# Two multiplications by the sine table of a state-space scan, moved from VectorE to GpSimd

## Chip, cores and metric

The kernel runs on one core of a Trainium2 chip. The metric is the time of one execution in microseconds of device time; the median over the runs is quoted. Engines are named as in the profile: PE (TensorE), DVE (VectorE), ACT (ScalarE), POOL (GpSimd), SP (which issues the loads here).

## What is computed

The program is a two-layer model on 4096 tokens of width 1024: a state-space mixer (S5), a short convolution, and after each of them a mixture of experts. The change is in the scan of the state-space mixer, which is this part of the reference, for 64 groups of 16 channels with 64 complex states each:

```python
def chunk_step(carry, u_blk):
    h_re, h_im = carry
    bu_re = jnp.einsum('btgk,gpk->btgp', u_blk, bb_re)
    bu_im = jnp.einsum('btgk,gpk->btgp', u_blk, bb_im)
    A_re, A_im, S_re, S_im = lax.associative_scan(
        _complex_affine_combine, (a_re, a_im, bu_re, bu_im), axis=1)
    st_re = S_re + A_re * h_re[:, None] - A_im * h_im[:, None]
    st_im = S_im + A_re * h_im[:, None] + A_im * h_re[:, None]
    y = (jnp.einsum('btgp,gkp->btgk', st_re, cr)
         - jnp.einsum('btgp,gkp->btgk', st_im, ci))
    return (st_re[:, -1], st_im[:, -1]), y
```

## The kernel before

The function `ssm_scan` cuts the sequence into 128 chunks of 32 steps and takes the 64 groups in 16 batches of four. In every batch each chunk's input is turned into one complex contribution per state (V, in PSUM as `pV`, real parts on partitions 0 to 63, imaginary parts on 64 to 127). The contributions are unwound by an angle, so that the recurrence over chunks has a real factor only, run through a real scan, and wound back to the state before each chunk. An unwinding is a complex multiplication by cos and sin: one product with the cosine table, one product of the half-swapped copy (`vs` or `gs_`, made by ACT) with the sine table, and their sum or difference. Both tables of a batch lie in `rot[s]`, s being the batch's parity.

For each batch DVE and POOL also build two tables of powers per group: `O` (33 by 16 values, powers times C) and `pt` (32 by 16, powers times B). Each table is the sum of a first product, which DVE makes (L917 and L904), and a second product, which POOL makes into a buffer of its own (`t2o`, L872, and `t2p`, L863); DVE adds the two (L924 and L911).

The engines are five instruction streams written out by hand and joined by semaphores alone. Call the batch B.

- PE: `states(B)` transposes the inputs and the `pt` tables and makes V; `response(B)` (L1139) makes the impulse response from `O`, so it waits for the four finished tables `O` of B; then `inside` (L1149) and `carry` (L1155) make the outputs of batch B-1.
- DVE, `prepare(B)`: `table_o` for groups 0 and 1, then 2 and 3; `table_p` of batch B+1 for groups 0 and 1; `out_k` (L931, L933: the response out of PSUM, after PE's `response(B)`); `unwound(B)` (L941 times sine, L942 times cosine, L944 sum, L948 the scan of four groups); `table_p` of B+1 for groups 2 and 3; `wound(B)` (L956 times cosine, L958 times sine, L960 difference).
- ACT: copies out of PSUM, `swap_v` (L1014, as soon as V is there), `swap_g` (L1021, after the scan), and the GELU of the outputs (L1028).
- POOL: L872 and L863 for the tables to come, each released by DVE's addition that frees its buffer.

Of the kernel before, what the change touches and what calls it, by code (L numbers as in the profile page):

```python
# [27 lines left out]
ALU = mybir.AluOpType  # L28
# [3 lines left out]
P = 128  # L32
# [9 lines left out]
BG = 4  # L42
# [24 lines left out]
def at(i, s, d=0, slots=2):  # L67

    return i + (s + d) // slots, (s + d) % slots
# [682 lines left out]
def ssm_scan(core, ident, tab, u_stage, u_halves, u_dram, rot_dram, y_dram, k_dram, partial, mod_dram):  # L752
# [17 lines left out]
    rot_ld, v_psum, v_swapped = core.sem("s_rot_loaded", 2), core.sem("s_v_in_psum"), core.sem("s_v_swapped")  # L770
    w_step, w_ready, g_ready = core.sem("s_w_step"), core.sem("s_w_ready"), core.sem("s_g_ready")
    g_swapped, x_step, before = core.sem("s_g_swapped"), core.sem("s_before_step"), core.sem("s_before_ready")
    y_psum, y_out, y_st = core.sem("s_y_in_psum"), core.sem("s_y_out"), core.sem("s_y_stored", 2)
    ones_set, sum_ld, sum_psum, sum_out, sumT_psum, sumT_out, sum_st = \
        (core.sem(f"s_sum_{n}") for n in ("ones", "loaded", "in_psum", "out", "turned", "turned_out", "stored"))
# [2 lines left out]
    with ExitStack() as ctx:  # L778
# [10 lines left out]
        rot = core.sbs(ctx, "s_rot", 2, [P, 2, BG, P])  # L789
        vs, w, g_, gs_ = (core.sb(ctx, f"s_{n}", [P, BG, P]) for n in ("v_swap", "w", "g", "g_swap"))  # L790
# [12 lines left out]
        def number(i, s, g):  # L803

            return (2 * i + s) * BG + g
# [49 lines left out]

        @block.gpsimd
        def _(pool):
            def term_p(i, s):
                for g in range(BG):
                    n = number(i, s, g)  # L860
                    gs = bass.ds(n, 1)
                    pool.wait_ge(p_ready, n + 1)
                    pool.tensor_tensor(t2p[g][:], tab.b2[:, gs, :].broadcast_to([P, L, CH]),  # L863
                                       tab.pi[:, gs, 0:L].squeeze(1).unsqueeze(2).broadcast_to([P, L, CH]), ALU.mult) \
                        .then_inc(p_term, 1)

            def term_o(i, s):
                for g in range(BG):
                    n = number(i, s, g)
                    gs = bass.ds(n, 1)  # L870
                    pool.wait_ge(o_ready, n + 1)
                    pool.tensor_tensor(t2o[g][:], tab.c2[:, gs, :].broadcast_to([P, L + 1, CH]),  # L872
                                       tab.pi[:, gs, :].squeeze(1).unsqueeze(2).broadcast_to([P, L + 1, CH]), ALU.mult) \
                        .then_inc(o_term, 1)

            pool.memset(pad[:], 0.0).then_inc(zeroed, 1)
            for g in range(BG):
                pool.memset(z[g][:], 0.0).then_inc(zeroed, 1)
            pool.memset(diag[:], 0.0).then_inc(zeroed, 1)
            pool.memset(ones[:], 1.0).then_inc(ones_set, 1)  # L880
            term_o(0, 0)
            term_p(0, 0)
            term_p(0, 1)

            def body(i, first, last):
                for s in range(2):
                    if not (last and s == 1):
                        term_o(*at(i, s, 1))
                    if not last:
                        term_p(i + 1, s)  # L890
            pairs(pool, NB // 2, body)

        @block.vector
        def _(dve):
            dve.sem_inc(p_ready, BG)
            dve.sem_inc(o_ready, BG)
            dve.sem_inc(before, 2)
            dve.sem_inc(w_ready, 2)

            def table_p(i, s, gs):  # L900
                for g in gs:
                    n = number(i, s, g)
                    dve.wait_ge(p_psum, n + 1)
                    dve.tensor_tensor(pt[g][:], tab.b1[:, bass.ds(n, 1), :].broadcast_to([P, L, CH]),  # L904
                                      tab.pr[:, bass.ds(n, 1), 0:L].squeeze(1).unsqueeze(2).broadcast_to([P, L, CH]), ALU.mult) \
                       .then_inc(p_half, 1)
                for g in gs:
                    n = number(i, s, g)
                    dve.wait_ge(p_half, n + 1)
                    dve.wait_ge(p_term, n + 1)  # L910
                    dve.tensor_tensor(pt[g][:], pt[g][:], t2p[g][:], ALU.add).then_inc(p_ready, 1)  # L911

            def table_o(i, s, gs):
                for g in gs:
                    n = number(i, s, g)
                    dve.wait_ge(y_psum, n + 1)
                    dve.tensor_tensor(O[s][g][:], tab.c1[:, bass.ds(n, 1), :].broadcast_to([P, L + 1, CH]),  # L917
                                      tab.pr[:, bass.ds(n, 1), :].squeeze(1).unsqueeze(2).broadcast_to([P, L + 1, CH]), ALU.mult) \
                       .then_inc(o_half, 1)
                for g in gs:  # L920
                    n = number(i, s, g)
                    dve.wait_ge(o_half, n + 1)
                    dve.wait_ge(o_term, n + 1)
                    dve.tensor_tensor(O[s][g][:], O[s][g][:], t2o[g][:], ALU.add).then_inc(o_ready, 1)  # L924

            def out_k(i, s):
                b = 2 * i + s
                dve.wait_ge(k_psum, b + 1)
                dve.wait_ge(diag_set, BG)
                dve.wait_ge(k_st[s], 16 * i)  # L930
                dve.scalar_tensor_tensor(out=ks[s][:, 0:CH], in0=diag[:], scalar=tab.skip[:, bass.ds(b, 1)],  # L931
                                         in1=pK[:, 0:CH], op0=ALU.mult, op1=ALU.add)
                dve.tensor_copy(ks[s][:, CH:], pK[:, CH:]).then_inc(k_out, 1)  # L933

            def unwound(i, s):

                b = 2 * i + s
                cos, sin = rot[s][:, 0], rot[s][:, 1]
                dve.wait_ge(v_swapped, 2 * b + 2)
                dve.wait_ge(rot_ld[s], 16 * i + 16)  # L940
                dve.tensor_tensor(vs[:], vs[:], sin, ALU.mult).then_inc(w_step, 1)  # L941
                dve.tensor_tensor(w[:], pV[s][:], cos, ALU.mult).then_inc(w_step, 1)  # L942
                dve.wait_ge(w_step, 2 * b + 2)
                dve.tensor_tensor(w[:], w[:], vs[:], ALU.add).then_inc(w_ready, 1)  # L944
                dve.wait_ge(w_ready, b + 3)
                for g in range(BG):
                    n = number(i, s, g)
                    dve.tensor_tensor_scan(g_[:, g, :], tab.rad[:, bass.ds(n, 1)].broadcast_to([P, P]), w[:, g, :], 0.0,  # L948
                                           ALU.mult, ALU.add).then_inc(g_ready, 1)

            def wound(i, s):

                b = 2 * i + s
                cos, sin = (rot[s][:, h, :, 0:P - 1] for h in range(2))
                dve.wait_ge(g_ready, BG * b + BG)
                dve.tensor_tensor(sx[s][:, :, 1:], g_[:, :, 0:P - 1], cos, ALU.mult).then_inc(x_step, 1)  # L956
                dve.wait_ge(g_swapped, 2 * b + 2)
                dve.tensor_tensor(gs_[:, :, 0:P - 1], gs_[:, :, 0:P - 1], sin, ALU.mult).then_inc(x_step, 1)  # L958
                dve.wait_ge(x_step, 2 * b + 2)
                dve.tensor_tensor(sx[s][:, :, 1:], sx[s][:, :, 1:], gs_[:, :, 0:P - 1], ALU.subtract).then_inc(before, 1)  # L960

            def prepare(i, s, first, more):
                ii, ss = at(i, s, 1)
                table_o(i, s, (0, 1))
                table_o(i, s, (2, 3))
                if first:
                    table_p(i, s, (0, 1))
                elif more:
                    table_p(ii, ss, (0, 1))
                out_k(i, s)  # L970
                if first:
                    table_p(i, s, (2, 3))
                    table_p(ii, ss, (0, 1))
                unwound(i, s)
                if more:
                    table_p(ii, ss, (2, 3))
                wound(i, s)

            for s in range(2):
                dve.memset(sx[s][:, :, 0:1], 0.0).then_inc(start, 1)  # L980
            dve.wait_ge(start, 2)
            prepare(0, 0, True, True)

            def body(i, first, last):
                for s in range(2):
                    if not (last and s == 1):
                        prepare(*at(i, s, 1), False, not last)
            pairs(dve, NB // 2, body)
# [1692 lines left out]
```

## Time and profile before

| | |
|---|---|
| median of 3 runs | 6389.26 us (6386.25 to 6392.2) |
| time of the profiled execution | 6387.28 us |
| its span, first to last instruction | 6385.6 us |
| granted TensorE clock, mean | 0.97 |
| the scan within the span | about 499 to 871 us |

The span is the profile's own; the time of the same execution holds 1.7 us more around it. A row of the timeline gives the start and the duration of a run of like instructions on one engine; consecutive instructions of one engine overlap by about 0.08 us in the records, so prices below go from start to start.

### The profile page before, as it was taken

How to read it: one execution, taken by the hardware profiler on the slowest of the kernel's cores; microseconds unless marked ns; L12 is line 12 of the kernel's file. 1: busy time of each engine (PE TensorE's matmuls, PEld its weight loads, DVE VectorE, ACT ScalarE, POOL GpSimd, SP SyncE). 2: the span in 40 equal slices, each digit the busy share in tenths (PEclk: the TensorE clock that was granted, in tenths of full speed). 3: DMA queues.
4: the chain of work that ended last, by engine and by line, in shares of the span. 5: the costliest groups of instructions: out<-in, count | busy, mean ns of one | idle time of the engine just before them, and what ended most of it. 6: DMA issues, size and time to landing. Idle time of an engine off the chain costs nothing. (4 is left out here: it accounts for less than half of the span.)

```text
span 6385.6 us, 84348 instructions
## 1 busy us (share of the span) xinstructions
PE 5999.9 (94%) x28942; PEld 4901.0 (77%) x28943; DVE 3413.6 (53%) x4936; ACT 1964.2 (31%) x3104; POOL 1818.0 (28%) x1598
## 2 busy tenths in 40 slices
PE   7798989999799999999979999999996999999993
PEld 5676668888678888888868888887885888888882
DVE  5679954544555545555434322224776454556554
ACT  2113432222244434434335100001113333444433
POOL 6886538840012223222210000000000222223222
PEclk9998999999899999999989999999998999999996
DMA  4545564432247666767555534443444665777766
GB/s 134 163 155 176 179 202 150 145 123 79 112 152 217 204 177 204 217 204 217 152 160 184 197 146 168 160 150 125 153 158 149 177 190 165 218 217 242 217 192 250
DMA packets 527653, 1114.30 MB, mean 175 GB/s; under 512 B 47966, under 2 KB 121790, under 8 KB 526474
## 3 DMA queue, kind: packets, MB, share of 16 engines
q1 hardware_dynamic: 411392, 821.84, 37.2%
q0 software_dynamic: 77536, 272.55, 16.7%
q10 hardware_dynamic: 38570, 17.88, 1.0%
q8 instruction: 94, 1.54, 0.1%
q14 instruction: 61, 0.49, 0.0%
HBM read 841.47 MB, written 270.16 MB: 174 GB/s over the span
## 5 line engine op out<-in xcount | busy, mean ns | idle before, releaser
L2131 DVE SCALAR_TENSOR_TENSOR m_o<-m_pO,m_weight_of,m_gate 128x512 f32<-128x512 f32 x320 | 238.8, 749 | 725.8 <-PE m_pO L1879 463.2
L2098 DVE TENSOR_TENSOR m_w_lo<-m_w_raw,m_w_hi 128x1024 fp32r<-128x1024 f32 x512 | 597.2, 1220 | 0.1
L1787 POOL COPY m_gather_now<-m_gather_of 128x1 int32 (+1 forms) x164 | 186.7, 1139 | 1263.5 <-DMA x<-m_o,m_scatter_now 913.6
L139 PE MATMUL m_pA<-m_w_lo,m_xT_hi 128*128 128x512 f32 x1280 | 516.7, 404 | 6.7 <-DVE m_xT_lo L2109 6.7
L1875 PE MATMUL m_pO<-m_w_lo,m_hT_hi 128*128 128x512 f32 x1280 | 512.8, 401 | 0.5 <-ACT m_hT_hi L1939 0.5
L1922 ACT ACTIVATE m_w_hi<-m_w_raw 128x1024 fp32r<-128x1024 f32 x512 | 505.4, 1053 | 0.0
L141 PE MATMUL m_pA<-m_w_hi,m_xT_hi 128*128 128x512 f32 x1280 | 502.6, 393 | 0.0
L1934 ACT ACTIVATE m_xT_hi<-m_pX 128x512 fp32r<-128x512 f32 x320 | 191.5, 599 | 1002.2 <-PE m_pB L141 993.9
L140 PE MATMUL m_pA<-m_w_hi,m_xT_lo 128*128 128x512 f32 x1280 | 499.8, 390 | 0.0
L1875 PE MATMUL m_pO<-m_w_hi,m_hT_hi 128*128 128x512 f32 x1280 | 498.9, 390 | 0.0
L139 PE MATMUL m_pB<-m_w_lo,m_xT_hi 128*128 128x512 f32 x1280 | 498.1, 389 | 0.0
L141 PE MATMUL m_pB<-m_w_hi,m_xT_hi 128*128 128x512 f32 x1280 | 498.0, 389 | 0.0
L140 PE MATMUL m_pB<-m_w_hi,m_xT_lo 128*128 128x512 f32 x1280 | 497.9, 389 | 0.0
L139 PE MATMUL glu_pM<-glu_w_lo,glu_sT_hi 128*128 128x512 f32 x1024 | 409.3, 400 | 1.7 <-DVE glu_w_lo L1465 1.7
L140 PE MATMUL glu_pM<-glu_w_hi,glu_sT_lo 128*128 128x512 f32 x1024 | 401.1, 392 | 0.0
L141 PE MATMUL glu_pM<-glu_w_hi,glu_sT_hi 128*128 128x512 f32 x1024 | 400.2, 391 | 0.0
L2104 DVE TENSOR_TENSOR m_w_lo<-m_w_raw,m_w_hi 128x1024 fp32r<-128x1024 f32 x256 | 306.5, 1219 | 75.3 <-issue 64.6
L1879 PE MATMUL m_pO<-m_w_hi,m_hT_lo 128*128 128x512 f32 x1280 | 342.1, 389 | 0.0
L2109 DVE TENSOR_TENSOR m_xT_lo<-m_pX,m_xT_hi 128x512 fp32r<-128x512 f32 x320 | 220.3, 689 | 202.2 <-ACT m_xT_hi L1934 202.2
L2499 POOL DMA_DIRECT2D zT<-conv_z x62 | 33.7, 543 | 1031.3 <-DVE conv_z L2542 1015.1
L1790 POOL DMA_INDIRECT m_rows<-hn,m_gather_now x164 | 277.6, 1693 | 140.8 <-POOL m_gather_now L1787 132.9
L1928 ACT ACTIVATE m_w_hi<-m_w_raw 128x1024 fp32r<-128x1024 f32 x256 | 256.6, 1052 | 190.6 <-PE m_pO L1879 188.3
(496 smaller groups left out, 13592.2 us busy)
## 6 DMA issues: line engine op xcount, KB each, us to landing
m_w_raw<-in_moe_w_dram SPq DMA_DIRECT2D x384, 1024.0 KB, 7.3
conv_x_hi<-hT_hi SPq DMA_DIRECT2D x24, 2048.0 KB, 8.6
conv_x_lo<-hT_lo SPq DMA_DIRECT2D x24, 2048.0 KB, 13.3
glu_ada<-in_ada_w_dram POOLq DMA_DIRECT2D x96, 256.0 KB
a_x<-in_x_dram SPq DMA_DIRECT2D x32, 512.0 KB, 3.6
a_ada<-in_ada_w_dram POOLq DMA_DIRECT2D x64, 256.0 KB, 3.1
s_u<-u SPq DMA_DIRECT2D x64, 256.0 KB, 2.8
s_r<-k SPq DMA_DIRECT2D x64, 256.0 KB
```

The lines of the kernel that those rows point to most:

```text
L139: pe.matmul(out, lh, rl, start=start, stop=False)
L140: pe.matmul(out, ll, rh, start=False, stop=False)
L141: return pe.matmul(out, lh, rh, start=False, stop=stop)
L1790: pool.indirect_dma_start(xg[:], None, hn_dram, bass.IndirectOffsetOnAxis(ap=gx[:, 0:1], axis=0)) \
L1875: pe.matmul(pO[:, n, :], hT_hi[:, k, :], w[:, n, k, :], start=k == 0 and w is w2_low, stop=False)
L1879: last = pe.matmul(pO[:, n, :], hT_lo[:, k, :], w2_high[:, n, k, :], start=False, stop=k == KF - 1)
L1922: act.activation(W13[s][2][:, m, k:k + 2, :], W13[s][0][:, m, k:k + 2, :], ACT.Copy).then_inc(w13_hi, 1)
L1928: act.activation(w2_high[:, n, k:k + 2, :], w2_raw[:, n, k:k + 2, :], ACT.Copy).then_inc(w2_hi, 1)
L2098: tt(W13[s][1][:, m, k:k + 2, :], W13[s][0][:, m, k:k + 2, :], W13[s][2][:, m, k:k + 2, :].bitcast(F32), ALU.subtract).then_inc(w13_lo, 1)
L2104: tt(w2_low[:, n, k:k + 2, :], w2_raw[:, n, k:k + 2, :], w2_high[:, n, k:k + 2, :].bitcast(F32), ALU.subtract).then_inc(w2_lo, 1)
L2109: tt(xT_lo[:, 4 * q:4 * q + 4, :], pX[:, 4 * q:4 * q + 4, :], xT_hi[:, 4 * q:4 * q + 4, :].bitcast(F32), ALU.subtract).then_inc(xt_lo, 1)
L2131: dve.scalar_tensor_tensor(out=ob[:, n, :], in0=pO[:, n, :], scalar=wslot[:, bass.ds(tile_, 1)], in1=gate2[:, n, :], op0=ALU.mult, op1=ALU ...
```

## The change

The two products with the sine table leave DVE's `unwound` and `wound` and are made by POOL. POOL's order becomes, for batch B: its four terms of `O` of B, its terms of `pt` of B+1 for groups 0 and 1, the product of the swapped V with the sine, the terms of `pt` of B+1 for groups 2 and 3, the product of the swapped scan with the sine. Before it was: four terms of `O` of B+1 and four terms of `pt` of B+2, all ahead of need. DVE waits for two new semaphores, ahead of the sum and of the difference.

```diff
+    v_sin, g_sin = core.sem("s_v_times_sin"), core.sem("s_g_times_sin")
...
         def _(pool):
-            def term_p(i, s):
-                for g in range(BG):
+            def times_sin_v(i, s):
+                pool.wait_ge(v_swapped, 2 * (2 * i + s) + 2)
+                pool.wait_ge(rot_ld[s], 16 * i + 16)
+                pool.tensor_tensor(vs[:], vs[:], rot[s][:, 1], ALU.mult).then_inc(v_sin, 1)
+
+            def times_sin_g(i, s):
+                pool.wait_ge(g_swapped, 2 * (2 * i + s) + 2)
+                pool.tensor_tensor(gs_[:, :, 0:P - 1], gs_[:, :, 0:P - 1], rot[s][:, 1, :, 0:P - 1], ALU.mult).then_inc(g_sin, 1)
+
+            def term_p(i, s, gs):
+                for g in gs:
...
+            def prepare(i, s, more):
+                ii, ss = at(i, s, 1)
+                term_o(i, s)
+                if more:
+                    term_p(ii, ss, (0, 1))
+                times_sin_v(i, s)
+                if more:
+                    term_p(ii, ss, (2, 3))
+                times_sin_g(i, s)
+
             term_o(0, 0)
-            term_p(0, 0)
-            term_p(0, 1)
+            term_p(0, 0, range(BG))
+            term_p(0, 1, (0, 1))
+            times_sin_v(0, 0)
+            term_p(0, 1, (2, 3))
+            times_sin_g(0, 0)
 
             def body(i, first, last):
                 for s in range(2):
                     if not (last and s == 1):
-                        term_o(*at(i, s, 1))
-                    if not last:
-                        term_p(i + 1, s)
+                        prepare(*at(i, s, 1), not last)
...
             def unwound(i, s):
...
-                dve.tensor_tensor(vs[:], vs[:], sin, ALU.mult).then_inc(w_step, 1)
                 dve.tensor_tensor(w[:], pV[s][:], cos, ALU.mult).then_inc(w_step, 1)
-                dve.wait_ge(w_step, 2 * b + 2)
+                dve.wait_ge(w_step, b + 1)
+                dve.wait_ge(v_sin, b + 1)
...
             def wound(i, s):
...
-                dve.wait_ge(g_swapped, 2 * b + 2)
-                dve.tensor_tensor(gs_[:, :, 0:P - 1], gs_[:, :, 0:P - 1], sin, ALU.mult).then_inc(x_step, 1)
-                dve.wait_ge(x_step, 2 * b + 2)
+                dve.wait_ge(x_step, b + 1)
+                dve.wait_ge(g_sin, b + 1)
```

## Rows read from the trace of the kernel before

**Rows 1.** Windows, one stretch: length, then busy time (and instructions) of PE, weight load, DVE, ACT, POOL; granted clock, DMA share, GB/s.

```profile
660.00:680.00 20.00, 19.75 (x111) 13.71 (x110) 19.79 (x27) 8.39 (x19) 12.20 (x8) 1.00 0.76 232
```

**Rows 2.** Waits from 560 to 800 us: who waited for whom, total, times, longest.

```profile
POOL s_t2p L863 <- DVE s_pt L911: 59.3, 22, 4.1
...
PEld s_pY L1149 <- ACT s_stage L1028: 6.1, 10, 0.8
```

**Rows 3.** Timeline of DVE, one batch in the steady part: start, duration, line, tiles.

```profile
662.62 2.18 DVE L917 TENSOR_TENSOR s_o<-bc,pow 128x528 f32 x2
...
665.96 3.10 DVE L917 TENSOR_TENSOR s_o<-bc,pow 128x528 f32 x2
...
675.13 0.81 DVE L941 TENSOR_TENSOR s_v_swap<-s_v_swap,s_rot 128x512 f32<-128x512 f32 x1
...
682.54 1.43 DVE L960 TENSOR_TENSOR s_before<-s_before,s_g_swap 128x508 f32<-128x508 f32 x1
683.89 2.18 DVE L917 TENSOR_TENSOR s_o<-bc,pow 128x528 f32 x2
```

**Rows 4.** Timeline of POOL over the same batch; in brackets its idle time before.

```profile
665.58 2.91 POOL L872 TENSOR_TENSOR s_t2o<-bc,pow 128x528 f32 x2 [1.96 <-DVE s_o L924]
...
674.09 2.77 POOL L863 TENSOR_TENSOR s_t2p<-bc,pow 128x512 f32 x2 [1.35 <-DVE s_pt L911]
680.91 3.97 POOL L863 TENSOR_TENSOR s_t2p<-bc,pow 128x512 f32 x2 [4.05 <-DVE s_pt L911]
```

**Rows 5.** Timeline of DVE at the scan's end; POOL's last instruction starts at 820.1.

```profile
817.85 1.31 DVE L924 TENSOR_TENSOR s_o<-s_o,s_t2o 128x528 f32<-128x528 f32 x2
...
823.27 0.22 DVE L931 SCALAR_TENSOR_TENSOR s_k<-s_diag,skip,s_pK 128x16 f32<-128x16 f32 x1
...
824.00 0.67 DVE L941 TENSOR_TENSOR s_v_swap<-s_v_swap,s_rot 128x512 f32<-128x512 f32 x1
824.60 0.68 DVE L942 TENSOR_TENSOR s_w<-s_pV,s_rot 128x512 f32<-128x512 f32 x1
...
827.43 1.27 DVE L904 TENSOR_TENSOR s_pt<-bc,pow 128x512 f32 x2
...
829.82 0.68 DVE L956 TENSOR_TENSOR s_before<-s_g,s_rot 128x508 f32<-128x508 f32 x1
830.41 0.69 DVE L958 TENSOR_TENSOR s_g_swap<-s_g_swap,s_rot 128x508 f32<-128x508 f32 x1
...
831.74 1.32 DVE L917 TENSOR_TENSOR s_o<-bc,pow 128x528 f32<-128x528 f32 x2
...
835.45 1.32 DVE L924 TENSOR_TENSOR s_o<-s_o,s_t2o 128x528 f32<-128x528 f32 x2
```

**Rows 6.** Timeline of PE at the scan's end.

```profile
819.55 1.07 PE L1139 MATMUL s_pK<-s_o,s_z 128*32 128x512 f32 x8
...
838.59 2.12 PE L1120 MATMUL s_pV<-s_uT,s_p 128*128 128x128 f32 x16
840.64 1.06 PE L1139 MATMUL s_pK<-s_o,s_z 128*32 128x512 f32 x8
```

**Rows 7.** Timeline of DVE at the scan's start.

```profile
501.90 3.08 DVE L924 TENSOR_TENSOR s_o<-s_o,s_t2o 128x528 f32<-128x528 f32 x2
...
510.84 2.14 DVE L904 TENSOR_TENSOR s_pt<-bc,pow 128x512 f32<-128x512 f32 x2
...
541.62 1.31 DVE L924 TENSOR_TENSOR s_o<-s_o,s_t2o 128x528 f32<-128x528 f32 x2
```

**Rows 8.** Timeline of POOL, same stretch.

```profile
505.88 5.95 POOL L863 TENSOR_TENSOR s_t2p<-bc,pow 128x512 f32<-128x512 f32 x4
```

**Rows 9.** Timeline of ACT, same stretch.

```profile
531.58 1.28 ACT L1021 ACTIVATE s_g_swap<-s_g 64x512 f32<-64x512 f32 x2
...
542.11 1.21 ACT L1014 ACTIVATE s_v_swap<-s_pV 64x512 f32<-64x512 f32 x2 [1.21 <-PE s_pV L1120]
```

**Rows 10.** Instructions of line L217 (another phase): duration in ns, least/median/most.

```profile
L217 POOL TENSOR_TENSOR glu_ada_sum<-glu_ada,glu_ada_sum x84: 1276/1289/1737, 927.7 to 1355.3; 128x512 f32<-128x512 f32 x84
```

More of the change, by code:

```diff
@@ L937, in unwound @@
                 b = 2 * i + s
-                cos, sin = rot[s][:, 0], rot[s][:, 1]
+                cos = rot[s][:, 0]
                 dve.wait_ge(v_swapped, 2 * b + 2)
                 dve.wait_ge(rot_ld[s], 16 * i + 16)
-                dve.tensor_tensor(vs[:], vs[:], sin, ALU.mult).then_inc(w_step, 1)
                 dve.tensor_tensor(w[:], pV[s][:], cos, ALU.mult).then_inc(w_step, 1)
-                dve.wait_ge(w_step, 2 * b + 2)
+                dve.wait_ge(w_step, b + 1)
+                dve.wait_ge(v_sin, b + 1)
                 dve.tensor_tensor(w[:], w[:], vs[:], ALU.add).then_inc(w_ready, 1)
@@ L953, in wound @@
                 b = 2 * i + s
-                cos, sin = (rot[s][:, h, :, 0:P - 1] for h in range(2))
+                cos = rot[s][:, 0, :, 0:P - 1]
                 dve.wait_ge(g_ready, BG * b + BG)
                 dve.tensor_tensor(sx[s][:, :, 1:], g_[:, :, 0:P - 1], cos, ALU.mult).then_inc(x_step, 1)
-                dve.wait_ge(g_swapped, 2 * b + 2)
-                dve.tensor_tensor(gs_[:, :, 0:P - 1], gs_[:, :, 0:P - 1], sin, ALU.mult).then_inc(x_step, 1)
-                dve.wait_ge(x_step, 2 * b + 2)
+                dve.wait_ge(x_step, b + 1)
+                dve.wait_ge(g_sin, b + 1)
                 dve.tensor_tensor(sx[s][:, :, 1:], sx[s][:, :, 1:], gs_[:, :, 0:P - 1], ALU.subtract).then_inc(before, 1)
```

## The prediction

> **What bounds the kernel now.** The table of windows comes first: in the steady part of the scan DVE is busy 19.79 of 20 us and PE 19.75 [rows 1], so both are nearly full, at a granted clock of 1.00. The list of waits tells them apart: between 560 and 800 us no row has DVE waiting for anyone, POOL waits for DVE, and PE's weight loads wait for an ACT copy 10 times, 6.1 us in all [rows 2]. The timeline of DVE then gives the period: the first table instruction of a batch starts at 662.62 and of the next at 683.89, 21.27 us [rows 3]. PE alone needs 21.09 us from `response(14)` to `response(15)`, with the tables long finished [rows 6]. DVE sets the pace; PE follows 0.18 us below it. So a gain on DVE can be worth 0.18 us a batch and no more, while a loss counts in full.
>
> Why DVE is full shows where POOL has stopped. From 823.27 on, with POOL done, the same instructions take: `out_k` to `wound` 8.47 us (823.27 to 831.74), `table_o` 4.95 (831.74 to 835.45 and two more of 0.62), a half of `table_p` 2.39 (827.43 to 829.82) [rows 5]. A batch has one more such half: 15.81 us. The other 5.46 us of the 21.27 appear only beside POOL.
>
> The price of that is read where both engines have no gap. From 501.90 to 510.84 DVE starts six instructions, 1.49 us each [rows 7], and POOL's take 5.95 us for four, 1.49 each [rows 8]: one for one. Undisturbed, DVE's are 0.62 apart [rows 5]. So one POOL product holds up one DVE instruction by 0.87 us. The steady part repeats it: two L917 take 3.10 beside two POOL products and L960 1.43 in place of about 0.69 [rows 3, 4, 5]; the two L904 that follow the second pair of `t2o` are drawn out in the same way. Six of POOL's eight products a batch at 0.87 make 5.22 of the 5.46. The last two (674.09, [rows 4]) cost only the other 0.24: they lie over `out_k` and L942, whose operands come from PSUM, and L941 between these grows just from 0.67 to 0.81 [rows 3, 5].
>
> The Trainium skill bears on this (SBUF — State Buffer, Who interferes with whom): a VectorE instruction with two SBUF inputs and a GpSimd instruction that reads SBUF exclude each other, the later one blocked for the whole of the earlier. The exclusion is what the rows show, its length not: by the page's "whole instruction" a product of 1.39 us (half of 2.77, [rows 4]) would cost 1.39 and not 0.87, and ten of them 13.9 us a batch. By this estimate the sum below would be 5.2 us a batch larger and the time near 6485.
>
> **The change on DVE.** L941 and L958 go: 0.60 us (824.00 to 824.60) and 0.59 (829.82 to 830.41) [rows 5]. Their semaphore pauses stay, since L944 and L960 still wait for the product before them. A batch of DVE without POOL falls from 15.81 to 14.62 us.
>
> **The change on POOL.** Eight products a batch become ten. The trace has no sine product on POOL; the nearest is L217, two full 128x512 SBUF operands, 1.28 us at its least [rows 10], against 1.39 for a table term. Below, it costs DVE nothing, if it falls on PSUM instructions as the pair at 674.09 did; above, 1.28, if the whole product blocks. I take 0.87, as for the six products it most resembles. The question is then how many of the ten find DVE on PSUM instructions.
>
> POOL's order answers it. The V product starts as soon as V is swapped. PE finishes V just where its `response` would start (838.59 plus 2.12, against 840.64) [rows 6]; ACT swaps in 1.21 [rows 9], and another 0.1 goes for two hand-overs. Before, `response(14)` started 0.4 after the tables were done (817.85 plus 1.31, against 819.55) [rows 5, 6]. With a period T, V is early by T less 21.09, so the product starts 0.4 + 1.3 - (T - 21.09) after DVE's last L924. At T = 21.09 that is 1.7 us: the product and the two terms behind it would reach into `out_k`, which follows at 2.4. At T = 22.4 it is 0.4 and at 23.3 it is -0.5: all three fall on the L904 and L911 of `table_p`, each two-input, and are over before `out_k`. The slower DVE goes, the less is hidden; the first batch starts on the slow side (below). The G product starts 1.4 us after the scan (ACT's swap of 1.28 [rows 9] and 0.1) and falls on L911 or L956. Then POOL has six products without a gap (four terms of `O`, two of `pt`), as buffers and inputs are free: all six lie on L960 and `table_o`, before the sum that makes `O` ready. None of the ten is hidden:
>
> T = 14.62 + 10 x 0.87 = 23.32 us, against 21.27 before.
>
> **The new waits on POOL.** Behind the V product stand the terms of `pt` for groups 2 and 3; done at about -0.5 + 3 x 1.49 = 4.0 after the tables, wanted after a blocked half of `table_p`, `out_k`, the scan and two L904, at about 9. Behind the G product stand the terms of `O`: the first is wanted after two L917, 3 us later, and takes 1.49. DVE itself waits for the G product: done at 1.4 + 1.5 = 2.9 after the scan, wanted after a half of `table_p` with one blocking and L956, 2.39 + 0.87 + 0.7 = 4.0. Cover 1.1 us; without it, DVE idles for the difference. SP issues nothing new, and POOL issues no DMA in the scan.
>
> **Start and end.** In the first batch ACT's swap of G ends at 531.58 + 1.28 = 532.86, held by other work [rows 9]. POOL's product ends at about 534.2, L960 runs to 534.9, then `table_o(1)` takes 4.95 + 6 x 0.87 = 10.2 us: ready at 545.1, against 541.62 + 1.31 = 542.93 [rows 7]. That is +2.2 us; before, its terms were made ahead. By then V of batch 1 has long been swapped (543.32, [rows 9]), so its product meets two-input work at once. From `O` of batch 1 to that of batch 14 are 13 periods: before 276.2 us (to 819.16 [rows 5], 21.25 each), now 13 x 23.32 = 303.2, +26.9. Last, `response(15)`: before 840.64 - 819.16 = 21.5 after the tables of 14; now POOL has eight products in that stretch, 14.62 + 8 x 0.87 + 0.4 = 22.0: +0.5. From there on PE and the loads behind `out_k` set the end, as before.
>
> Sum: 2.2 + 26.9 + 0.5 = 29.6 us. On the profiled execution's own 6387.28 that makes 6416.9; this execution lies 1.98 us below the median of the runs shown, so I predict 6417.
>
> **The rivals.** A measurement of this kernel tells about 0.2%, 12.8 us.
>
> - Hidden, not slower: POOL's three products after the swap stay over `out_k` and L942, and the arbitration favours DVE elsewhere, so that DVE's batch fits under PE's 21.09. For it: the pair at 674.09 was nearly free, and 14.62 + 0.24 + 6 x 0.87 is only 20.1. Against it: six products stand over `table_o` in any order, and two more must be free beside the pair. It decides at 6.5 us a batch, all that POOL may cost. Time: 14 periods gain 0.17 (2.4 us) and the start about 0.9: 6384. Chance 0.05, most of it without a measurable difference.
> - Two of ten hidden, as before: T = 14.62 + 8 x 0.87 + 0.24 = 21.8, 13 x 0.57 + 2.7 = 10 us: 6397. One hidden: T = 22.45, +18 us: 6406. For them: the order of two requests within 0.1 us decides who is first. Against: the start of the V product moves earlier as T grows. Chances 0.10 and 0.17.
> - Late G product: POOL loses the port to a DVE run without a gap, as at 680.91, where two terms took 3.97 and not 2.77 [rows 4]. The product then ends 1.2 us later, and the cover of 1.1 is gone; or a sine product blocks for its full 1.28. Up to 0.4 us per product more, 0.8 a batch: +10 us, 6427. Chance 0.08.
> - The forecast, ten at 0.87: 6417, with plus or minus 5 for a price known to 0.03. Chance 0.60.
>
> **How the numbers follow.** Slower by over 0.2% (above 6402): forecast, late product and one hidden, 0.85. Within 0.2%: two hidden and most of the free case, 0.13. Faster: 0.02, since PE's floor leaves 3 us. For 8 in 10 I leave out the free case, the two hidden and the end of the late case: 6402 to 6426.
>
> **What would show it.** Right: a batch on DVE of 23 us; L904 of groups 0 and 1 and L911 with them at 1.5 us, L917 and L924 of all groups mostly at 1.5; POOL's idle time as two waits a batch, for ACT's two swaps; PE idle about 2 us ahead of `response`, released by L924. Wrong: a period near 21.1 with DVE waiting; POOL products still over `out_k`; or DVE idle ahead of L944 or L960, which would mean that the wait and not the port costs. The forecast fails if the price of a POOL product depends on its operands, which no row shows for the sine table.

## The result and the profile after

The changed kernel takes 6419.6 us (median of 5 runs, 6416.01 to 6423.33) against 6389.26 us: ratio 1.0047, interval 1.0033 to 1.0062, so 30 us slower. The forecast was 6417.

The lines have moved in the changed kernel. On DVE, L938 and L945 are `table_o` (L917, L924 before), L925 and L932 `table_p` (L904, L911), L952 and L954 `out_k`, L962 and L965 `unwound`, L969 the scan, L977 and L980 `wound`. On POOL, L882 and L873 are the table terms, L862 the V product, L866 the G product.

The windows, each of one batch of the changed kernel (columns as in [rows 1]):

```profile
660.20:684.00 23.80, 21.16 (x116) 14.21 (x112) 22.40 (x27) 9.26 (x20) 15.80 (x11) 1.00 0.47 143
684.00:707.80 23.80, 21.16 (x116) 14.21 (x112) 22.41 (x27) 9.26 (x20) 15.79 (x11) 1.00 0.58 187
```

A batch lasts 23.8 us where it lasted 21.27 [rows 3]. PE has 2.6 us without work in it at an unchanged clock of 1.00, POOL works 15.8 us, DVE is busy for 22.4 and now has a gap of its own. The waits from 560 to 800 us name it, beside the rows of [rows 2]:

```profile
POOL s_g_swap L866 <- ACT s_g_swap L1041: 53.5, 10, 6.1
...
POOL s_v_swap L862 <- ACT s_v_swap L1034: 25.7, 10, 5.2
PEld s_pK L1159 <- issue: 17.1, 9, 2.2
...
DVE s_before L980 <- POOL s_g_swap L866: 11.0, 9, 1.2
...
DVE s_w L965 <- POOL s_v_swap L862: 0.2, 1, 0.2
```

DVE waits for the G product 1.2 us in nine of the ten batches of this stretch, and practically never for the V product. PE stands about 2 us ahead of its response L1159; the profile names no releaser there, but in the batch below the response starts at 683.02, 0.1 us after the last L945 has ended. Two timelines show one batch, the answer to [rows 3] and [rows 4]; first DVE:

```profile
670.18 0.68 DVE L977 TENSOR_TENSOR s_before<-s_g,s_rot 128x508 f32<-128x508 f32 x1
672.09 1.48 DVE L980 TENSOR_TENSOR s_before<-s_before,s_g_swap 128x508 f32<-128x508 f32 x1 [1.22 <-POOL s_g_swap L866]
673.50 3.09 DVE L938 TENSOR_TENSOR s_o<-bc,pow 128x528 f32 x2
676.51 3.07 DVE L945 TENSOR_TENSOR s_o<-s_o,s_t2o 128x528 f32<-128x528 f32 x2
679.50 2.18 DVE L938 TENSOR_TENSOR s_o<-bc,pow 128x528 f32 x2
681.61 1.31 DVE L945 TENSOR_TENSOR s_o<-s_o,s_t2o 128x528 f32<-128x528 f32 x2
682.84 3.23 DVE L925 TENSOR_TENSOR s_pt<-bc,pow 128x512 f32 x2
686.00 2.14 DVE L932 TENSOR_TENSOR s_pt<-s_pt,s_t2p 128x512 f32<-128x512 f32 x2
688.06 0.22 DVE L952 SCALAR_TENSOR_TENSOR s_k<-s_diag,skip,s_pK 128x16 f32<-128x16 f32 x1
688.21 0.66 DVE L954 COPY s_k<-s_pK 128x496 f32<-128x496 f32 x1
```

and POOL:

```profile
669.27 2.72 POOL L866 TENSOR_TENSOR s_g_swap<-s_g_swap,s_rot 128x508 f32<-128x508 f32 x1 [6.10 <-ACT s_g_swap L1041]
671.95 5.58 POOL L882 TENSOR_TENSOR s_t2o<-bc,pow 128x528 f32 x4
677.50 3.00 POOL L873 TENSOR_TENSOR s_t2p<-bc,pow 128x512 f32 x2
682.40 1.66 POOL L862 TENSOR_TENSOR s_v_swap<-s_v_swap,s_rot 128x512 f32<-128x512 f32 x1 [1.90 <-ACT s_v_swap L1034]
684.02 2.97 POOL L873 TENSOR_TENSOR s_t2p<-bc,pow 128x512 f32 x2
```

The six products from 671.95 lie on L980, the first pair of L938, the first pair of L945 and one more L938: six instructions of about 1.5 us. The V product and the two terms behind it lie on both L925 and one L932, and are over at 686.99, ahead of `out_k` at 688.06; no POOL product covers a PSUM instruction any more. The G product starts at 669.27 and should take some 1.3 us (the last one, at 878.14, takes 1.26), but takes 2.72: DVE runs without a gap until L977 ends at 670.86, and only then does the product get through, while DVE waits for it.

From these rows the period is worked out again: 14.62 of undisturbed DVE, eight instructions held up by 0.87, one by the V product (the L925 pair takes 3.23, where the pairs beside two table terms take 3.07 and 3.09: 0.87 and 0.15 more, so 1.0), and 1.2 of waiting for G: 14.62 + 6.96 + 1.0 + 1.2 = 23.8, as seen.

### The profile page after: what moved, and what is told of

It is laid out like the page before. It is cut to its first block and busy times, and to the rows that moved or that the text cites. A ratio compares the mean times of both kernels' runs of the same rounds, so it can differ in the third digit from the quotient of the medians.

```text
span 6414.4 us, 84408 instructions
## 1 busy us (share of the span) xinstructions
PE 6004.4 (94%) x28942; PEld 4904.1 (76%) x28943; DVE 3428.9 (53%) x4904; ACT 1962.4 (31%) x3104; POOL 1865.2 (29%) x1630
```

## The experiments

Two theories stand against each other. A *period* is the time from one batch to the next. **Port:** a POOL product that reads SBUF holds up one DVE instruction with two SBUF inputs, and that price, times ten, is the loss. **Waiting:** what costs is that DVE, POOL and ACT now hand work to each other, so that DVE waits for the sine products. Periods below are DVE's.

| run | median us | ratio to the kernel before | period, us |
|---|---|---|---|
| changed kernel | 6419.6 | 1.0047 (1.0033 to 1.0062) | 23.81 |
| `e1_v_only` | 6412.2 | 1.0037 (1.0022 to 1.0051) | 23.19 |
| `e2_g_only` | 6412.7 | 1.0042 (1.0027 to 1.0056) | 23.33, some 21.88 |
| `e3_order_only` | 6399.6 | 1.0017 (1.0007 to 1.0027) | 21.27, later 22.72 |
| `e4_v_twice` | 6438.6 | 1.0079 (1.0062 to 1.0096) | 24.88 |
| `e5_memset` | 6389.6 | 1.0003 (0.9994 to 1.0013) | 21.09 |
| `e6_all_on_dve` | 6381.2 | 0.9991 (0.9982 to 1.0000) | 21.09 |
| `e7_pair_on_pool` | 6385.6 | 0.9996 (0.9987 to 1.0005) | 21.09 |
| `e8_sines_alone` | 6380.8 | 0.9989 (0.9979 to 0.9998) | 21.09 |

The kernel before measured 6387.7 and 6388.2 us beside these two groups of four.

**One product at a time.** In the first run `wound` is as before, in the second `unwound`, and POOL keeps the wait at that place without the product:

```diff
 # e1_v_only
-                pool.tensor_tensor(gs_[:, :, 0:P - 1], gs_[:, :, 0:P - 1], rot[s][:, 1, :, 0:P - 1], ALU.mult).then_inc(g_sin, 1)
...
+                dve.tensor_tensor(gs_[:, :, 0:P - 1], gs_[:, :, 0:P - 1], sin, ALU.mult).then_inc(x_step, 1)
...
 # e2_g_only
-                pool.tensor_tensor(vs[:], vs[:], rot[s][:, 1], ALU.mult).then_inc(v_sin, 1)
...
+                dve.tensor_tensor(vs[:], vs[:], sin, ALU.mult).then_inc(w_step, 1)
```

> Only the V product with the sine is made by POOL; the G product is DVE's again, POOL only waits where it made it. Port theory (each POOL product of SBUF operands holds up one two-input DVE instruction by 0.87 us): nine POOL products and 15.21 us of DVE make 15.21 + 9 x 0.87 = 23.0 us a batch, 6409 us in all. Rival, the cost is the waiting for POOL's sine products: only the wait for the G product was seen (1.2 us a batch), so it goes and DVE gets 0.6 back: 23.81 - 1.2 + 0.6 = 23.2. The two do not differ here; the run is read together with the next one.

> Only the G product with the sine is made by POOL; the V product is DVE's again. Port theory: one blocked instruction less (0.87 to 1.1) and 0.6 of DVE more, 23.81 - 1.0 + 0.6 = 23.4 us a batch, about 6414 us. Rival (waiting): the wait for G stays at 1.2 us and DVE has 0.6 more, 24.4 us a batch, about 6427 us.

With V alone the batch settles at 23.19, which tells the theories no better apart than expected; with G alone it settles at 23.33 (every third batch up to the tenth at 21.88). This second figure is the port theory's 23.4 and not the 24.4 of mere waiting, although DVE still waits 1.2 us for G: taking the V product off POOL gives DVE back more than the 0.6 that it costs DVE to make it. So the wait is there, but does not make the whole loss. Either product alone is already most of the loss, which neither theory had said outright; the next run shows why.

**The order alone.** Both products are DVE's again, on the lines of the kernel before; POOL keeps its new order and its two waits.

```diff
             def times_sin_v(i, s):
                 pool.wait_ge(v_swapped, 2 * (2 * i + s) + 2)
                 pool.wait_ge(rot_ld[s], 16 * i + 16)
-                pool.tensor_tensor(vs[:], vs[:], rot[s][:, 1], ALU.mult).then_inc(v_sin, 1)
...
             def times_sin_g(i, s):
                 pool.wait_ge(g_swapped, 2 * (2 * i + s) + 2)
-                pool.tensor_tensor(gs_[:, :, 0:P - 1], gs_[:, :, 0:P - 1], rot[s][:, 1, :, 0:P - 1], ALU.mult).then_inc(g_sin, 1)
...
```

> Both sine products are DVE's again, but POOL keeps the new order of its table terms, with its waits for the two swaps and no product behind them. Port theory: the pair of terms that was hidden behind PSUM instructions now falls on table work: 15.81 + 8 x 0.87 = 22.8 us a batch, about 6409 us, so that three quarters of the loss come from the order. Rival (the two sine products and the waits for them are the cost): 21.3 us a batch and 6389 us.

The time that the port theory gave is missed by 9 us and the rival's by 11, since this kernel takes two courses in one execution: a shorter one of 21.27 us a batch up to the tables of batch 9, a longer one of 22.72 from those of batch 10 on, close to each theory's figure in turn. The timelines on either side of the step, DVE and POOL in batch 8, then in batch 9:

```profile
699.35 1.28 DVE L930 TENSOR_TENSOR s_pt<-s_pt,s_t2p 128x512 f32<-128x512 f32 x2
...
699.82 3.18 POOL L871 TENSOR_TENSOR s_t2p<-bc,pow 128x512 f32 x2 [4.03 <-ACT s_v_swap L1033]
...
720.61 2.15 DVE L930 TENSOR_TENSOR s_pt<-s_pt,s_t2p 128x512 f32<-128x512 f32 x2
...
721.09 2.58 POOL L871 TENSOR_TENSOR s_t2p<-bc,pow 128x512 f32 x2 [4.03 <-ACT s_v_swap L1033]
```

POOL's pair starts 0.47 us after the first L930 in one and 0.48 in the other. At 0.47 DVE's second L930 still goes first (1.28 for two) and POOL's pair is drawn out to 3.18 and falls on `out_k` and the lines behind; at 0.48 POOL goes first and L930 takes 2.15, 0.87 more. From there the period is longer, V comes earlier against DVE's tables (the pair starts 0.23 us ahead of the first L930 in batch 10 and 1.7 ahead from batch 11 on), and the pair stays on two-input work. In batches 3 to 8 the pair came later than the first L930 by 1.36, 0.97, 0.80, 0.62 and then 0.47 twice: V moves earlier against the tables while DVE is slower than PE, as the prediction has it. What tipped it in batch 9 is not known: 0.47 and 0.48 are hardly apart in the records. Nor is it known whether the step falls in the same batch in other executions; the spread of this kernel's runs, 6392.1 to 6402.8, would go with other places for it.

With the longer course as base the periods add up: 22.72 - 0.60 + 1.07 (V, by the next run) is 23.19, as seen with V alone; 22.72 - 0.59 + 1.2 (G) is 23.33, as seen with G alone; both make 23.80, seen 23.81 in the changed kernel. Of the 2.54 us that a batch has lost, the order with its two waits is 1.45 and the two products are 1.09. This holds for a batch of the longer course; in time the run with the order alone loses 12 us, as it gets there late.

**One product more.** A product that nobody uses, ahead of the V product:

```diff
+        idle = core.sb(ctx, "s_idle", [P, BG, P])
...
+                pool.tensor_tensor(idle[:], rot[s][:, 0], rot[s][:, 1], ALU.mult)
                 pool.tensor_tensor(vs[:], vs[:], rot[s][:, 1], ALU.mult).then_inc(v_sin, 1)
```

> The changed kernel with one product more on POOL in each batch (cosine by sine table into a buffer that nobody reads), just ahead of the V product. Port theory: one more DVE instruction held up, 23.8 + 0.87 = 24.7 us a batch, about 6431 us. Rival (waiting): the V product was ready long before DVE asked for it, with some 4 us of cover, so one product more ahead of it changes nothing: 23.8 and 6420 us.

24.88 us a batch: 1.07 more, and 19 us more in all. DVE, then POOL:

```profile
717.24 3.43 DVE L927 TENSOR_TENSOR s_pt<-bc,pow 128x512 f32 x2
720.59 3.00 DVE L934 TENSOR_TENSOR s_pt<-s_pt,s_t2p 128x512 f32<-128x512 f32 x2
...
716.79 1.65 POOL L863 TENSOR_TENSOR s_idle<-s_rot 128x512 f32<-128x512 f32 x1 [1.90 <-ACT s_v_swap L1036]
718.40 1.71 POOL L864 TENSOR_TENSOR s_v_swap<-s_v_swap,s_rot 128x512 f32<-128x512 f32 x1
720.08 2.96 POOL L875 TENSOR_TENSOR s_t2p<-bc,pow 128x512 f32 x2
```

All four instructions of `table_p` are now held up, the first two by more (3.43 for the pair) than the last two (3.00). Nobody waits for the added product, so this is the price of the port alone: 1.07 us for a product of two full operands, where a table term costs 0.87.

**A write in place of the product.** POOL fills `vs` and `gs_` with zeros, so the terms with the sine are left out; `passed` is a semaphore that nobody waits for.

```diff
-                pool.tensor_tensor(vs[:], vs[:], rot[s][:, 1], ALU.mult).then_inc(v_sin, 1)
+                pool.sem_inc(passed, 1)
+                pool.memset(vs[:], 0.0).then_inc(v_sin, 1)
...
-                pool.tensor_tensor(gs_[:, :, 0:P - 1], gs_[:, :, 0:P - 1], rot[s][:, 1, :, 0:P - 1], ALU.mult).then_inc(g_sin, 1)
+                pool.sem_inc(passed, 1)
+                pool.memset(gs_[:, :, 0:P - 1], 0.0).then_inc(g_sin, 1)
```

> The changed kernel with a fill with zeros in place of each of the two sine products on POOL (both terms with the sine are left out of the unwinding and the winding). Order, waits and hand-overs stay; POOL writes SBUF and reads none there. Port theory, with the reading of SBUF as what excludes: neither holds DVE up, 14.62 + 8 x 0.87 = 21.6 us a batch, about 6396 us. Rival (the hand-overs between ACT, POOL and DVE are the cost): only the shorter time of a fill is saved, some 0.8 us, 23.0 us a batch, about 6409 us.

The time is that of the kernel before, 6389.6 us, and the period is PE's 21.09: more is gone than the port theory gave. DVE and POOL:

```profile
674.11 0.68 DVE L965 TENSOR_TENSOR s_w<-s_pV,s_rot 128x512 f32<-128x512 f32 x1
674.82 0.88 DVE L968 TENSOR_TENSOR s_w<-s_w,s_v_swap 128x512 f32<-128x512 f32 x1
675.84 2.01 DVE L972 TENSOR_TENSOR_SCAN s_g<-rad,s_w 128x128 f32<-128x128 f32 x4
...
678.96 1.28 DVE L935 TENSOR_TENSOR s_pt<-s_pt,s_t2p 128x512 f32<-128x512 f32 x2
680.16 0.67 DVE L980 TENSOR_TENSOR s_before<-s_g,s_rot 128x508 f32<-128x508 f32 x1
680.87 1.45 DVE L983 TENSOR_TENSOR s_before<-s_before,s_g_swap 128x508 f32<-128x508 f32 x1
...
673.61 0.53 POOL L864 MEMSET s_v_swap<- 128x512 f32 x1 [5.46 <-ACT s_v_swap L1037]
674.09 2.52 POOL L876 TENSOR_TENSOR s_t2p<-bc,pow 128x512 f32 x2
679.32 0.52 POOL L869 MEMSET s_g_swap<- 128x508 f32 x1 [2.70 <-ACT s_g_swap L1044]
```

The fill at 679.32 lies on L935, which keeps its undisturbed 1.28 for two, and DVE does not wait for it. The Trainium skill (SBUF — State Buffer, Who interferes with whom) says that a VectorE instruction with two SBUF inputs contends with a GpSimd instruction that reads SBUF and not with one that only writes; these rows agree. The hand-overs are all still there and cost nothing that the period shows. The part that the expectation had missed is the pair of terms behind V: it starts at 674.09 here, behind the tables. L965, which reads PSUM, is not drawn out under it; L968 and the scan are, 0.88 and 2.01 us in place of the 0.69 and 1.37 that they take in the changed kernel, some 0.8 us together. So about seven instructions' worth of holding up is left and not eight: 14.62 + 7 x 0.87 = 20.7 us, under PE's 21.09.

**No product on POOL, and other splits.** In the first run all second products of the tables are made by DVE; in the second POOL keeps those of `pt` for groups 0 and 1; in the third POOL makes the two sine products and nothing else.

```diff
 # e6_all_on_dve, in table_p behind the first product (table_o alike); POOL's loop is gone
+                    dve.tensor_tensor(t2p[g][:], tab.b2[:, bass.ds(n, 1), :].broadcast_to([P, L, CH]),
+                                      tab.pi[:, bass.ds(n, 1), 0:L].squeeze(1).unsqueeze(2).broadcast_to([P, L, CH]), ALU.mult) \
+                       .then_inc(p_term, 1)
```

> The kernel before with nothing on POOL in the scan's loop: DVE makes the eight second products of a batch too. Port theory: eight products of 0.62 in place of eight blockings, 15.81 + 8 x 0.62 = 20.8 us a batch, under PE's 21.09, so PE sets the pace; with 12 instructions of 0.62 in place of some 11 us ahead of the first response, about 7 us less in all, 6381 us. Rival (the long instructions beside POOL are DVE's own pace, and POOL takes real work off it): 21.27 + 8 x 0.62 = 26.2 us a batch, about 6455 us.

> As the run with all products on DVE, but POOL keeps the two terms of pt for groups 0 and 1, which it makes while DVE is on PSUM instructions. Port theory: hidden there, DVE needs 15.81 + 6 x 0.62 + 0.24 = 19.8 us a batch, and PE's 21.09 sets the pace, 6381 us, no different from all on DVE. Rival as there: 21.27 + 6 x 0.62 = 25.0 us, about 6440 us.

> All table products on DVE and only the two sine products on POOL, which then is otherwise idle. Port theory: DVE 14.62 + 8 x 0.62 = 19.6, plus 1.1 for the V product and 1.2 for the G product as seen in the changed kernel, 21.9 us a batch, about 6391 us: slower than all on DVE by some 10 us. Rival (they cost only because POOL's table terms crowd them): 19.6 us, PE sets the pace at 21.1, no slower than all on DVE, 6381 us.

All three run at PE's 21.09 us a batch. The window of one batch, all on DVE:

```profile
660.00:681.09 21.09, 20.84 (x114) 14.27 (x113) 20.67 (x38) 9.37 (x20) 0.00 (x0) 1.00 0.73 218
```

and with the sines alone on POOL:

```profile
660.00:681.09 21.09, 20.84 (x115) 14.27 (x114) 19.48 (x35) 9.36 (x21) 5.19 (x2) 1.00 0.77 233
```

With eight instructions more in a batch DVE is busy 20.67 us, and the kernel is some 7 us faster than the kernel before (its interval reaches to 1.0000). So the eight products on POOL did not relieve DVE: that is the port theory's 20.8, and nothing of the rival's 26.2. The pair kept on POOL brings nothing over that: its period is the same, and its median is 4.4 us above that of all on DVE (6381.0 to 6388.4 against 6378.8 to 6385.4), where no difference was expected. In the two traces 2.6 us of that stand ahead of the steady part: from the first table to PE's second response it takes 41.5 us, all on DVE 38.9.

One such pair on POOL:

```profile
666.14 2.32 POOL L864 TENSOR_TENSOR s_t2p<-bc,pow 128x512 f32 x2 [18.85 <-DVE s_pt L904]
```

The third run went against its expectation: 6380.8 us, no slower than all on DVE. The timeline of POOL and the two DVE lines around the G product:

```profile
664.41 1.27 POOL L862 TENSOR_TENSOR s_v_swap<-s_v_swap,s_rot 128x512 f32<-128x512 f32 x1 [12.21 <-ACT s_v_swap L1009]
669.37 3.92 POOL L866 TENSOR_TENSOR s_g_swap<-s_g_swap,s_rot 128x508 f32<-128x508 f32 x1 [3.69 <-ACT s_g_swap L1016]
...
671.49 0.68 DVE L952 TENSOR_TENSOR s_before<-s_g,s_rot 128x508 f32<-128x508 f32 x1
673.39 0.69 DVE L955 TENSOR_TENSOR s_before<-s_before,s_g_swap 128x508 f32<-128x508 f32 x1 [1.22 <-POOL s_g_swap L866]
```

DVE's tables are now ready some 2.5 us ahead of PE's response, so V comes late against DVE's tables: its product starts at 664.41 over `out_k` and is not drawn out (1.27). Port theory had it on two-input work and so gave 21.9. The wait for G is still there, 1.22 us a batch, but DVE, busy for 19.48, has that much to spare under PE's 21.09. It is no gain for DVE either: its 19.48 and the wait make 20.7, where all on DVE took 20.67. The rival named the right time for a reason that this run does not test: the sine products are free here since DVE is no longer what sets the pace.

## Why the prediction was right

- *DVE sets the pace, PE 0.18 us below it.* Right. All four runs that relieve DVE come down to 21.09 and no further. With all on DVE the kernel gains 7 us: 14 periods of 0.18 are 2.5, and 4.4 come from the start (38.9 us from the first table to the second response, 43.3 before).
- *A POOL product holds up one two-input DVE instruction by 0.87 us.* Right for table terms. For the V product it was mis-sized: 1.07, by the run with one product more. The G product holds up nothing while it is kept waiting; it is the wait that costs.
- *None of the ten is hidden, as V comes earlier the slower DVE goes.* Right, and the strongest step: the V product starts 0.52 us ahead of the end of the last L945 (L924 before), with -0.5 forecast. Nine products hold DVE up and the tenth makes it wait. The V product was not early from the first batch, as the prediction had it: in batch 2 the product started 2.8 us after the tables and in batches 3 and 4 at 1.3 and 0.4; from batch 5 on it started ahead of their end.
- *The waits.* V: cover as forecast, no wait. G: wrong. The forecast had the product blocking one instruction and ending 2.9 us after the scan, with 1.1 us of cover; it ends 4.1 us after it (671.99 against 667.88). A wait stood only as a rival with a chance of 0.08, the late G product, and that rival's mechanism is what happened in nearly every batch: POOL loses to a gapless run of DVE. The rival's price was too high, since the wait of 1.2 us takes the place of the blocking of 0.87 and is not added to it.
- *A sign of being wrong that came.* The prediction named DVE idle ahead of L960 as a sign "that the wait and not the port costs". DVE is idle there, now L980, for 1.2 us. Yet the wait is not the loss: G adds 1.2 - 0.59, some 0.6 us, to the 2.54 that a batch loses, by the sum above, and the run without G on POOL still loses 24 us.
- *Terms of the sum.* The steady period is 23.81 against 23.32: 0.2 more for V and 0.3 more for G. The 13 periods still come to 304.8 us, near the 303.2 forecast, only since the first ones were shorter than the steady ones. Start, from the first table on, +4.1 against +2.2: the V product of batch 1 and the term behind it fell on `table_o(1)` as well. Last batch +0.7 against +0.5. Together +33.4 in place of 29.6. The span grew by 28.8 only: in this execution the first table of `O` was ready 2.3 us earlier, before the change does anything, and the stretch from the last response to the scan's end was 2.1 us shorter. Neither was followed up. So the direction and the size of the loss were reasoned out, but that the time came within 3 us is partly luck: a period forecast too short, early batches shorter than the steady ones and these two stretches made up for each other.
- *The rule of whole instructions* (6485) is refuted for its length, and the estimate had the length too high. A product that meets no two-input instruction takes less than the 1.39 us it was worked out from: with the pair kept on POOL two table terms take 2.32 us, 1.16 each, and a sine product takes 1.27. A blocked instruction loses less than that, 0.87 and 1.07 us.

## What to carry to other kernels

Before an operation is moved from DVE to POOL, compare what DVE saves (here 0.60 us) with what a POOL product costs it (0.87 to 1.07). For products of this size with all operands in SBUF the trade was a loss where DVE set the pace. It was free or nearly so where POOL's work lay under DVE instructions that read PSUM, or where DVE had time to spare. A helper that is fed just in time can also lose cover that it had when it ran ahead: in the steady part the order alone, with its waits, was more than half of what a batch lost. No order was tried that keeps the table terms a batch ahead and puts the two products between them. And look at what such a kernel already has on POOL: taking all of it back was a little faster than before.

## What was not expected of the hardware

- A POOL product can be held back over several DVE instructions: the G product, 1.3 us by itself, took 2.72 and, against a longer run of DVE without a gap, 3.92 us, and got through when DVE paused. The prediction had seen this for a pair of table terms and gave it little weight.
- Yet in a dense mixture both engines take turns one for one (1.49 us each). What decides between the two is not shown; in the run with the order alone the outcome changed while the records of the two starts were 0.01 us apart, and the period with it, from 21.27 to 22.72 us a batch.
